# A decoder layer on eight cores: attention turns and value products one product later, and a transpose moved inside the output product

### What is the reference?

```python
xn = rmsnorm(x, g_mix)
proj = xn @ w_in                    # short conv (B, C, h), q, k, v, indexer, memory query, gates
y_a = (b_a * causal_dwconv(c_a * h_a, conv_a_w)) @ w_a_out
y_b = dsa_attention(q, k, v, qi, ki, wi) @ w_b_out      # 8 heads, each query sees its top 128 keys
y_m = softmax(qm @ km.T / sqrt(128)) @ vm @ w_m_out     # 4 heads over 256 memory tokens
merged = gates[:, :, 0] * y_a + gates[:, :, 1] * y_b + gates[:, :, 2] * y_m
x = x + merged @ w_o
up = causal_dwconv(rmsnorm(x, g_ffn) @ w_up, conv_f_w)  # width 2 x 2816
gate, val = jnp.split(up, 2, axis=-1)
return x + (jax.nn.silu(gate) * val) @ w_down
```

### What does the change do?

It has two parts. In `plan()` the steps `turn` and `av` of the eight local heads (units 0 to 7) come four and five products after the unit's scores in place of three and four; the memory heads keep three and four. And the second turn of `merged` keeps its place in the list for ACT and DVE, but PE issues it inside the product `("wo", 1)`, part 0, between the first two and the last two of its four tiles, in place of ahead of it.

```diff
@@ plan() @@
+        if (kind, i) == ("wo", 1):
+            add(("turn", ("mg", 1)))
         if (kind, i) == ("wo", 3):
             add(("turn", ("x2", 0)))
...
             product("product", (kind, i), 0)
-            if kind == "wm":
+            if (kind, i) == ("wm", 0):
                 later(1, ("turn", ("mg", i)))
...
             together = (u,) if u > 7 else (u, u + 1) if u % 2 == 0 else ()
-            for what, products in (("score", 0), ("exp", 1), ("normalise", 2), ("turn", 3), ("av", 4)):
+            wait = 1 if u < 8 else 0
+            for what, products in (("score", 0), ("exp", 1), ("normalise", 2), ("turn", 3 + wait), ("av", 4 + wait)):
@@ do_product() on PE @@
                     if part == 0:
                         pe.wait_ge(mg_lo, 1)
-                        last = own_rows(ps, slice(0, 512), (mT_hi, mT_lo), p, start=True, stop=False)
+                        if key[1] == 1:
+
+                            own_rows(ps, slice(0, 512), (mT_hi, mT_lo), p, stop=False, ks=range(2))
+                            do_turn(("mg", 1))
+                        last = own_rows(ps, slice(0, 512), (mT_hi, mT_lo), p, stop=False, ks=range(2 * key[1], 4))
@@ the walk through the steps on PE @@
-                elif kind == "turn" and step[1][0] != "x2":
+                elif kind == "turn" and step[1] != ("mg", 1) and step[1][0] != "x2":
                     do_turn(step[1])
```

### Where does the old version spend its time?

How to read it: one execution, slowest core, us unless ns; L and a number is a source line. 1 busy time by engine, 2 the same in 40 slices (tenths; PEclk the granted TensorE clock), 3 DMA queues, 4 the chain that set the end, 5 groups by cost and what they waited for, 6 DMA issues and landing times.

```text
span 314.6 us, 5451 instructions; the slowest of 8 cores (310.3 to 314.6 us)
## 1 busy us (share of the span) xinstructions
PE 296.0 (94%) x2070; PEld 235.0 (75%) x2070; DVE 255.4 (81%) x466; ACT 186.8 (59%) x315; POOL 27.4 (9%) x38
## 2 busy tenths in 40 slices
PE   8879999999999999997959999979899999999993
PEld 8779976899739994664536755644899989999951
DVE  1465894699899999999697869962568999999994
ACT  3567984795484157776487687221464556666821
POOL 2002771301010110000000000000000000000030
PEclk9979999999999999999979999979999999999999
DMA  6999989737339905999969999998979999999701
GB/s 162 232 312 325 324 289 318 280 138 267 121 113 343 335 27 208 319 326 329 362 209 283 326 337 322 351 352 261 341 255 338 310 339 341 342 330 349 297 0 33
DMA packets 13272, 85.29 MB, mean 271 GB/s; under 512 B 1532, under 2 KB 1660, under 8 KB 3904
## 3 DMA queue, kind: packets, MB, share of 16 engines
q1 hardware_dynamic: 12760, 83.83, 80.0%
q0 software_dynamic: 272, 1.05, 0.9%
q10 hardware_dynamic: 216, 0.09, 0.1%
HBM read 84.70 MB, written 0.26 MB: 270 GB/s over the span
## 4 chain that ended last, share of the span: by engine, by line
DVE 50%; PE 33%; issue 6%; DMA 4%; ACT 3%; POOL 1%; SPq 1%; ACTq 0%; DVEq 0%
DVE wlo L1058 26%; PE bank L1200 9%; PE bank L1202 9%; PE bank L1201 9%; DMA raw<-panel 4%; DVE taps L1164 3%; DVE conv L1173 3%; ACT whi L860 2%; PE bank L1246 2%; DVE work L1101 2%; DVE m L1100 2%; DVE taps L1159 2%; DVE prob L1121 2%; DVE e_stats L1124 1%; DVE up_t L1155 1%
## 5 line engine op out<-in xcount | busy, mean ns | idle before, releaser
L1058 DVE TENSOR_TENSOR wlo<-raw,whi 128x1024 fp32r<-128x1024 f32 (+2 forms) x113 | 129.3, 1188 | 15.5 <-ACT whi L860 15.2
L860 ACT ACTIVATE whi<-raw 128x1024 fp32r<-128x1024 f32 (+2 forms) x114 | 110.3, 1021 | 5.4 <-DMA raw<-panel 2.7
L1253 PE MATMUL bank<-x_t,raw 128*128 128x66 f32 x352 | 54.2, 252 | 0.9 <-DVE x_t L986 0.6
L1253 PEld LDWEIGHTS bank<-x_t,raw 128*128 128x128 f32 x352 | 51.5, 190 | 1.6 <-issue 0.9
L1200 PE MATMUL bank<-whi,xn_hi 128*128 128x256 f32 x128 | 37.1, 290 | 3.5 <-DVE wlo L1058 3.3
L1202 PE MATMUL bank<-wlo,xn_hi 128*128 128x256 f32 x128 | 36.7, 287 | 0.0
L1201 PE MATMUL bank<-whi,xn_lo 128*128 128x256 f32 x128 | 36.7, 286 | 0.0
L1200 PE MATMUL bank<-whi,xo_hi 128*68 128x512 f32 (+2 forms) x96 | 35.6, 374 | 0.0
L1201 PE MATMUL bank<-whi,xo_lo 128*68 128x512 f32 (+2 forms) x96 | 34.2, 360 | 0.0
L1202 PE MATMUL bank<-wlo,xo_hi 128*68 128x512 f32 (+2 forms) x96 | 34.2, 359 | 0.0
L1200 PEld LDWEIGHTS bank<-whi,xn_hi 128*128 128x128 f32 x128 | 24.9, 195 | 4.5 <-DVE wlo L1058 3.0
(11 more groups left out here) (216 smaller groups left out, 553.6 us busy)
## 6 DMA issues: line engine op xcount, KB each, us to landing
raw<-panel SPq DMA_DIRECT2D x71, 1024.0 KB, 9.4
raw<-panel SPq DMA_DIRECT2D x4, 512.0 KB, 11.7
x_tok<-x SPq DMA_DIRECT2D x4, 512.0 KB, 18.6
raw<-panel SPq DMA_DIRECT2D x2, 592.0 KB, 22.6
x_feat<-x_features SPq DMA_DIRECT2D x1, 1024.0 KB, 17.1
mem_feat<-mem_features SPq DMA_DIRECT2D x1, 1024.0 KB, 11.1
mem_tok<-mem POOLq DMA_DIRECT2D x1, 1024.0 KB, 12.4
x_feat<-x_features SPq DMA_DIRECT2D x2, 256.0 KB, 5.4
```

Source lines behind the costliest of these rows:

```text
L860: act.activation(whi[split_at[p] % N_SPLIT][:, sl], raw[place[p]][:, sl], ACT.Copy)\
L1058: dve.tensor_tensor(wlo[at][:, sl], raw[place[p]][:, sl], whi[at][:, sl], ALU.subtract)\
L1253: return pe.matmul(ps[:, c * UPR:(c + 1) * UPR], w[:, k, c * P:(c + 1) * P], x2_t[:, k, :], start=start, stop=stop)
```

### How fast was the old version?

| | before |
|---|---|
| device time, median of 3 runs | 314.98 us (314.39 to 315.17) |
| the profiled execution's own time | 316.38 us |
| its span on the slowest core, core 0 | 314.6 us |
| spans of the eight cores | 310.3 to 314.6 us |
| busy, of the span: PE, DVE, ACT, POOL | 94%, 81%, 59%, 9% |
| read from memory by a core | 84.70 MB, 270 GB/s over the span |
| chain that ended last, by engine | DVE 50%, PE 33%, issue 6%, DMA 4%, ACT 3% |

### What was predicted before the run?

PE, DVE and the transfers each bound a part. Engines gain 2.0 + 3.1 = 5.1 us, but the transfers let core 3 gain only 2.2, so 2.4 off the time: 312.5 us, range 309.8 to 314.2.

### What happened to the run time?

Change in run time: -0.99%.

The changed kernel took 313.17 us (median of 14 runs), the kernel before, beside it, 316.57 (14 runs). The ratio is 0.9901, with a 95% interval of 0.9876 to 0.9926. Some executions of either kernel take 10 us or more longer, with the cores of a die at a lower granted clock; a ratio with an interval leaves them out, a median does not. The medians differ by 3.4 us; 2.4 were forecast. The profiled execution took 312.25 us against 316.38 of before, 4.1 less, for which the same 2.4 were forecast (316.38 to 314.0). The time is inside the range.

The account below looks back on a forecast made before the run.

Parts of the forecast that it names:

- the engines' gain: Core 0, both parts together before any limit by the loads: -2.0 - 3.1 = -5.1 us at 220 us.
- the cap by the transfers: Weight loads from 210 us on: core 3 can gain only 2.0 + 0.25 = 2.2 us, so the time falls 2.4 us.
- Part A: Local heads' turns and value products one product later on PE: -2.0 us on core 0, bounds 0 and -2.0.
- DVE's wait at the first `merged`: DVE's wait for PE's first `wa` product, around 189 us: shrinks from 2.0 us to about 0.
- Part B: Second `merged` turn inside the output product: hole filled and no half clock, -3.1 us on core 0, bounds -1.4 and -3.1.
- The sign named for the cap: Tail after 280 us: ACT would wait for loads on several cores.
- Rival 1: Loads let the whole gain of the engines through: 314.98 - 5.1 = 309.9 us; chance 0.12.
- The rate itself: DMA from 250 to 290 us: 338 GB/s at a share of 0.99, taken as fixed.
- Rivals 2 to 4: The first of these: 6.8 us half clock behind turn 5's hole, 312.6 us; worst form 313.3, chance 0.05.
- rival 4: Slower: PE at half clock from turn 5 on for over 10 us, 155 to 165 us; 316.6 us, chance 0.07.
- rival 3: No difference: idle transfer time moves instead of closing, the tail stays on its loads; 314.7 to 315.2 us, chance 0.11.

Follow-up runs that it names:

- e9: The kernel before, unedited, run again on a third chip: 339.17 us, beside 338.52 us for the kernel before there.
- e8: Changed kernel with the up panels kept whole from the FFN's sixth pair on loading half their rows (output not the layer's): 314.17 us, 0.9893 of the kernel before.
- e6: Changed kernel with DVE's half of one split put behind the read of `b`'s turn: 311.64 us, 0.9814 of the kernel before.
- e5: Changed kernel, unedited, run again as the measure for runs beside it: 313.68 us, 0.9878 of the kernel before.
- e4: Changed kernel with the turn of `b` and its low part one product later too: 319.45 us, 0.990 of the kernel before.

### Why was the prediction right, point by point?

The time fell inside the range and the two parts worked as described, but the step that turned the engines' gain into the forecast time, the cap by the transfers, was wrong. That the time still came near is in part luck.

**Part A, the orders on PE: right.** No wait on the normalised probabilities (L1048 now), turn 4 at once, turn 5 3.96 us late for DVE's read of `b` (4.3 forecast), half clock behind it as core 0 had it, no wait for `yb_lo`. Size: 2.0 us forecast, 1.7 measured on core 0 (68.1 to 66.4). Cores 2 and 3 gained 0.3 or less there. Core 3 had no half clock in that stretch before, although its hole was 3.13 us; core 2 had one behind the first hole, at 149.2 us, and its second hole was 1.56 us instead of 3.1. The bounds held, the term was 0.3 too large.

**DVE's wait at the first `merged` was to shrink from 2.0 to 0: wrong**, it stayed 2.00. The step took DVE's clock times before it as fixed. But between 167 and 182 us DVE waits for ACT's splits (0.72 us in the row at 180.04), and ACT for PE's products ahead of them (0.50 in the row at 178.38), so all of them came with PE. The sum was not hurt by it, as the first `merged` still came 2.3 us earlier on core 0, 0.6 of it from the start: PE's gain was passed on whole, by another way than I wrote.

**Part B, hole and clock: right.** Hole 1.79 to 0.40 (forecast some 0.5), no half clock at the output product on any core (8.3 to 5.3 us: 3.0, forecast 3.1; on cores that had none, 6.7 to 5.3: 1.4, the lower bound). One reason for it was read from core 0 alone: the clock is 1.00 around its 1.43 us hole, but on cores 2 and 6 of the same trace the half clock begins at 149.2 and 149.0 us, 1.0 and 2.2 us behind the same hole. The conclusion held, with 0.34 to 0.42 us of idle on all eight cores.

**A half clock at the FFN's start: missed.** It fell on cores 0, 2 and 6 in the profile of after (18.7 to 19.9 us, 1.2 each), on none of the first profile of before; e9, the kernel before on another chip, has it too, so it comes without A and B as well. No term of the sum and no rival had it: I looked for the clock only next to the holes that the change touches. So the engines' gain was not 5.1 but 3.5 us on core 0 (1.7 + 3.0 - 1.2).

**What the transfers let through: wrong, and it carried the forecast.** It capped core 3 at 2.2 us, from the idle DMA time of 210 to 250 us and the slack of the last load. Core 3 gained 4.5: 1.3 by an earlier first score, 0.3 by A, 3.0 by B. e8 shows that fewer bytes give nothing, e6 that more engine time comes through. The failing inference was "ACT waits for loads, so the time waits for them". I had not asked what ACT would wait for otherwise, and that is DVE (e8: 28.3 us).

The sign named for the cap hardly came either: after 280 us ACT waits for loads on two of eight cores of the profile after, 0.7 and 0.2 us. And the trace of before held a test of it: from the first `x2` sum to the end it took 98.6 us on seven cores and 99.0 on core 7, whether the sum came at 211.7 us (core 4) or at 215.9 (core 0), so a core that was 4 us earlier ended 4 us earlier.

Rival 1 had the mechanism, at 309.9, and named the engines' 5.1; with the sizes as measured, its own time is 314.98 - 3.5 = 311.5 on core 0. The forecast's time, 312.5, stands nearer to the 313.17 measured by luck, for a reason that isn't its own: a cap that is not there took off 2.7 us, while 1.6 were missing in the engines and the kernel before, in its further runs, has a median of 316.57 instead of 314.98. By ratio, 312.5 to 314.98 is 0.992, against the 0.990 measured.

The rate itself did hold: 335 GB/s at a share of 1.01 after, against 338. The Trainium skill (HBM Reference, Specifications) gives about 358 GB/s for each of two streaming cores; the 335 agree with it to 6%, in a stretch where e8 shows that the rate is not what binds.

**Rivals 2 to 4.** A 6.8 us half clock behind the new hole did come on some cores (cores 4 and 7 in the profile after, 67.7 and 67.2 us instead of 66.4; core 3 in e5, 67.7): its price is 0.8 to 1.3 us, forecast 1.7. No core had more than two such stretches there, so nothing of rival 4 was seen, and rival 3 fell with the transfers.

### What carries over to other kernels?

A wait for a load is a cost only if the engine would not have waited for something else: look at the largest waits of that engine beside it, and try the kernel with fewer bytes before a cap on the gain is taken from the DMA share. When an operation is moved past another in a queue with two banks, the next wait is named by the bank's last reader, and the cure is on that reader's queue: one split behind the read instead of ahead of it was worth 2.0 us, where moving the turn itself (e4) only moved the hole. The worth of filling a hole depends on how fast the engine that idles in it runs: 3.0 us with a half clock behind the hole, 1.4 without, 0 where the same engine ran at 0.81 and had no hole.

### What did the hardware show that was not expected?

Besides the 1.2 and 2.4 GHz levels there is a granted clock of 0.81: never in the first profiles, for stretches about 28, 94, 128 and 190 us on a second chip (21 to 61 us a core) and for 125 to 224 us a core on a third, with a matmul of 0.43 us where full clock gives 0.40. There the kernel before took 322.81 and 338.52 us, and an edit's worth was another: B 1.1 us and 0 instead of 2.4, A 3.1 and 2.8 instead of 1.2, each by its stretches, on the mean of the cores.

The half clock doesn't come by the hole alone. The same 1.74 to 1.79 us ahead of the `merged` turn were followed by it on five of eight cores, 1.43 to 1.45 us ahead of turn 4 on two of eight, 3.11 to 3.13 us ahead of turn 6 on five of the six cores that had it, 0.59 us at the FFN's start on three of eight in two profiles of the changed kernel and on one of eight in e8, and on none or five of eight cores of the kernel before with the same 0.59 (first profile, e9). The cores, the stretches before it and the start differ by microseconds only. What decides it is open.
